# Moving ScalarE's fp32 weight rounding ahead of its PSUM reads in a paired expert loop

## The chip, the cores and the metric

One core of a Trainium2 chip runs the whole program. The metric is the device time of one execution in microseconds (us). The profile times are counted from the first instruction of the profiled execution.

## The reference

Two blocks run one after the other on 256 tokens of width 1024. The first has two hybrid layers; the second has two mixer layers, a dense SwiGLU and, at the end, a mixture of 8 experts with top-2 routing. The change touches only the mixture, cut here to what matters:

```python
D_MODEL, D_FF_EXPERT, N_EXPERTS, TOP_K = 1024, 3584, 8, 2
def swiglu(h, wg, wu, wd):
    return (jax.nn.silu(h @ wg) * (h @ wu)) @ wd
def moe_swiglu(h, w_router, wg, wu, wd):
    xt = h.reshape(-1, D)
    logits = (xt @ w_router).astype(jnp.float32)
    top_v, top_i = lax.top_k(logits, TOP_K)
    gates = jax.nn.softmax(top_v, axis=-1)
    gate = jnp.sum(jax.nn.one_hot(top_i, N_EXPERTS) * gates[..., None], axis=1)
    for e in range(N_EXPERTS):
        y = y + gate[:, e:e + 1] * swiglu(xt, wg[e], wu[e], wd[e])
```

## The kernel before

All weights are fp32. A product is made from reduced-precision pieces: each weight chunk of 1 MB (128 partitions x 4 x 512) is loaded into one of six `raw` buffers, ScalarE rounds it to `whi` (two instructions of 128x1024, in `act_hi_moe`, line 1041), VectorE forms the rest `wlo = raw - whi` (two instructions, `dve_lo_moe`, line 1428), and TensorE multiplies with both. There are four `whi` buffers and three `wlo` buffers, so ScalarE may round chunk i+4 once TensorE is through with chunk i, and VectorE may make `wlo` of chunk i+3 at that same moment. The semaphore `split_used` counts the chunks that TensorE has finished.

The experts are run in four pairs: a heavy job (up to 128 tokens, 3 matmuls of 128x512 for each of 4 blocks, 12 a step, lines 2665 to 2667) and a light job (up to 64 tokens, 8 matmuls a step, lines 2680 and 2681). A step is one weight chunk. A job has 42 steps: gate `g` and value `u` for three column groups of 1024 (four steps each), both for one of 512 (two steps each), then 14 down steps `d`. A pair has 84 steps, in an order written out as a list: `FIRST_ORDER` for pair 0 (twelve heavy steps ahead, then alternating, then twelve light ones), `PAIR_ORDER` for pairs 1 to 3. All five engines walk the same list, and `plan_of` derives from it at which step an extra piece of work is done. Pair 3 stands in a hardware loop that runs once here.

After the last `g` step of a heavy group ScalarE reads the two PSUM banks with Silu (line 1339), one instruction for each bank. The following heavy `u` step of the same group writes the same two banks, so TensorE waits for each bank's Silu there (`heavy_bank_free`). The first bank is complete halfway through the last `g` step, and a semaphore, `h_half_ps`, tells so. After the last light `g` step ScalarE copies two banks to `row_l` (line 1347), and the next light `u` step waits for it (`light_waits`); the light `u` banks are copied likewise (line 1353) for the next light `g` step. In pairs 1 to 3 one light step lies between a heavy group's last `g` step and its first `u` step, and one heavy step between the light ones. In pair 0 the first two groups have no step between.

At the end of a job its result `y` is read by ScalarE (`y_read`, line 1323), its rest is made by VectorE (line 2091), TensorE scatters it back to token order (lines 2629 and 2630, 8 matmuls), and VectorE adds it to `x` (line 2079, two instructions). The heavy scatter stands two steps behind the heavy job's last step, the light scatter in the next pair, behind the step numbered `scat_l`. Each engine runs its instructions in order.

Of the kernel before, what the change touches and what calls it, by code (L numbers as in the profile page):

```python
# [217 lines left out]
def group_cols(q):  # L218

    return slice(q * WIDE, q * WIDE + NC * len(blocks_of(q)))  # L220
# [6 lines left out]
def merged(order):  # L227
# [4 lines left out]

LEAD = 12
FIRST_ORDER = [0] * LEAD + [0, 1] * (len(JOB) - LEAD) + [1] * LEAD
PAIR_ORDER = ([0, 0, 1, 1, 0, 1, 0, 1] + [0, 1] * 4 * (BLOCKS - 2) + [0, 1, 0, 0, 1, 0, 1, 1]
              + [0, 0, 0] + [1, 0] * (len(JOB_DOWN) - 3) + [1, 1, 1])


def plan_of(order, first):

    steps = merged(order)

    def ends(b, which, later=0):
        return {i + later: s.chunk.block for i, s in enumerate(steps)
                if s.b == b and s.chunk.which == which and s.chunk.last}

    def both(which):
        return tuple(ends(b, which) for b in (HEAVY_JOB, LIGHT_JOB))

    up_end = max(max(ends(b, "u")) for b in (HEAVY_JOB, LIGHT_JOB))  # L250
    y_out = {i: b for b in (HEAVY_JOB, LIGHT_JOB) for i in ends(b, "d", 3 if first and b == HEAVY_JOB else 0)}
    gather = {up_end + 5 + r: r for r in range(ROUNDS)}
    scat_h = max(min(y_out) + 2, max(gather) + 2)
    return Plan(steps, both("g"), both("u"), ends(HEAVY_JOB, "u", 2), ends(LIGHT_JOB, "g", 2), ends(LIGHT_JOB, "g", 4),
                ends(LIGHT_JOB, "u", 2), ends(LIGHT_JOB, "u", 4), ends(LIGHT_JOB, "u", 5), y_out, up_end + 1, gather, LEAD if first else 6,
                None if first else 1, scat_h)


FIRST = plan_of(FIRST_ORDER, True)
# [86 lines left out]
def build(nc, A):  # L346

    ctx = ExitStack()
    with ctx:
# [273 lines left out]
        def act_h_of(p):  # L623

            return act_h[:, 4 * (p % 2):4 * (p % 2) + 4, :]

        def in_blocks(bank):

            return bank.rearrange("p (k n) -> p k n", n=PART)

        def h_bank(p, which):

            return acc[:, HEAVY_JOB, p % 2 if p < 2 * WIDE_BLOCKS else "gu".index(which), :]

        def h_tp(q):

            return tp[:, 0:2, :].rearrange("p b n -> p (b n)")[:, 0:NC * len(blocks_of(q))]
# [144 lines left out]
        def first(j):  # L782

            return isinstance(j, int) and j == 0
# [301 lines left out]
        def scalar_program(act):  # L1086
# [207 lines left out]
            nc.scalar.activation(xnhi[:, :, :], xw[:, :, :], ACT.Copy).then_inc(xn_hi, 1)  # L1294
            act.wait_ge(lg_ready, 1)
            nc.scalar.activation(lg[:, :, :], lg[:, :, :], ACT.Exp).then_inc(expl_ready, 1)
            nc.scalar.activation(stat[:, 6:7], con[:, 0:1], ACT.Silu)

            def gathered(n, r, cols):
                act.wait_ge(xg_ps, ROUNDS * n + r + 1)  # L1300
# [16 lines left out]
            def y_read(j, i, b):  # L1317

                act.wait_ge(split_used, number(AT_MOE, i + 1, PER, j))
                if not first(j) or b:  # L1320
                    act.wait_ge(scat_ps, 2 * j + b)
                for h in range(2):
                    nc.scalar.activation(yghi[:, h * NC:(h + 1) * NC], acc[:, b, h, :], ACT.Copy).then_inc(yg_hi, 1)

            def pair(j, plan):
                done = GROUPS * j
                for i in range(PER):
                    if i in plan.y_out:
                        y_read(j, i, plan.y_out[i])
                    if i in plan.gate[HEAVY_JOB]:  # L1330
                        q = plan.gate[HEAVY_JOB][i]
                        if not first(j) or q:
                            act.wait_ge(hT_ps, done + q)
                        for p in blocks_of(q):
                            if p % 2 == 0 and q < WIDE_BLOCKS:
                                act.wait_ge(h_half_ps, 2 * WIDE_BLOCKS * j + 2 * q + 1)
                            else:
                                act.wait_ge(split_used, number(AT_MOE, i + 1, PER, j))
                            nc.scalar.activation(act_h_of(p), in_blocks(h_bank(p, "g")), ACT.Silu).then_inc(hg_silu, 1)
                    if i in plan.gate[LIGHT_JOB]:  # L1340
                        q = plan.gate[LIGHT_JOB][i]
                        act.wait_ge(split_used, number(AT_MOE, i + 1, PER, j))
                        if q:
                            act.wait_ge(luT_ps, done + q)
                        elif not first(j):
                            act.wait_ge(scat_ps, 2 * j)
                        nc.scalar.activation(row_l[:, 0:NC * len(blocks_of(q))], l_banks(q, "g"),
                                             ACT.Copy).then_inc(lg_copied, 1)
                    if i in plan.value[LIGHT_JOB]:
                        q = plan.value[LIGHT_JOB][i]  # L1350
                        act.wait_ge(split_used, number(AT_MOE, i + 1, PER, j))
                        act.wait_ge(lgT_ps, done + q + 1)
                        nc.scalar.activation(row_l[:, 0:NC * len(blocks_of(q))], l_banks(q, "u"),
                                             ACT.Copy).then_inc(lu_copied, 1)

                    act_hi_moe(act, i + HIGH, j)

                    if i in plan.turn_h:
                        q = plan.turn_h[i]
                        act.wait_ge(hT_ps, done + q + 1)  # L1360
                        nc.scalar.activation(ahi2[:, group_cols(q)], h_tp(q), ACT.Copy).then_inc(h_hi, 1)

                    if i in plan.silu_l:
                        q = plan.silu_l[i]
                        act.wait_ge(lgT_ps, done + q + 1)
                        if not first(j) or q:
                            act.wait_ge(l_lo, done + q)
                        nc.scalar.activation(l_act_of(q), l_tp(q, "g"), ACT.Silu).then_inc(l_silu, 1)
                    if i in plan.split_l:
                        q = plan.split_l[i]  # L1370
                        act.wait_ge(l_act, done + q + 1)
                        nc.scalar.activation(l_parts(q)[0], l_blocks(l_act_of(q)), ACT.Copy).then_inc(l_hi, 1)

                    if first(j) and i in LIGHT_GATHER:
                        gathered(1, LIGHT_GATHER[i], (PART, PART + LIGHT))
                    if i == plan.back:
                        act.wait_ge(back_ps, j + 1)
                        nc.scalar.activation(backT[:, :, :, :].rearrange("p b t n -> p (b t n)"), tp[:, 3, :],
                                             ACT.Copy).then_inc(back_ready, 1)
                    if i in plan.gather:  # L1380
                        gathered(j + 2, plan.gather[i], (0, PART + LIGHT))

            for j in range(WRITTEN_OUT):
                if j == WRITTEN_OUT - 1:
# [1495 lines left out]
```

## Time and profile before

| | |
|---|---|
| time, median of 3 runs | 1569.15 us (1568.72 to 1569.84) |
| the profiled execution's own time | 1569.15 us |
| its span, first to last instruction | 1567.3 us |
| TensorE busy | 1512.5 us, 97% |
| VectorE busy | 1278.0 us, 82% |
| ScalarE busy | 1097.2 us, 70% |
| HBM read | 461.27 MB |
| mean granted TensorE clock | 0.987 of full |

TensorE's ends are modelled: a matmul of 512 columns is shown as 0.39 us, while the next starts 0.23 us after it, so the starts of the steps are what is to be read. The mixture of experts begins at about 669 us and takes the rest of the span.

### The profile page before, as it was taken

The numbers are of one execution on the slowest core, as the hardware profiler recorded it, in microseconds if no ns is written. First come the engines' busy times: TensorE is split into PE (matmuls) and PEld (weight loads), VectorE is DVE, ScalarE is ACT, GpSimd is POOL, SyncE is SP. The second block draws the span as 40 slices with busy tenths as digits, with TensorE's granted clock in tenths as the row PEclk, the third lists the DMA queues.
The fourth block names the chain that finished last, engine by engine and source line by source line (L and its number), as shares of the span: only waits on it lengthen the run. The fifth ranks groups of instructions, "written<-read, shape, count | busy, mean of one in ns | idle before, by whom it ended". The sixth has DMA issues, their size and how long they took to land.

```text
span 1567.3 us, 20980 instructions
## 1 busy us (share of the span) xinstructions
PE 1512.5 (97%) x7379; PEld 1258.4 (80%) x7379; DVE 1278.0 (82%) x1519; ACT 1097.2 (70%) x1418; POOL 119.5 (8%) x242
## 2 busy tenths in 40 slices
PE   6999999999999999699999999999999999999996
PEld 5788788888888888588888788888788887788884
DVE  5686585667455456779999999999999999999998
ACT  4665574554444356278888888888788888788887
POOL 3433441202000010100000000000000000000000
PEclk9999999999999999799999999999999999999998
DMA  9545543535546553559999999999999999999996
GB/s 324 210 156 161 175 145 131 188 117 179 188 135 215 188 195 109 193 182 367 402 407 404 404 396 408 401 402 402 394 407 409 397 400 404 388 409 405 400 397 243
DMA packets 153703, 463.70 MB, mean 296 GB/s; under 512 B 7951, under 2 KB 12445, under 8 KB 153469
## 3 DMA queue, kind: packets, MB, share of 16 engines
q1 hardware_dynamic: 150656, 454.85, 77.3%
q0 software_dynamic: 1888, 5.31, 1.3%
q10 hardware_dynamic: 1052, 2.19, 0.4%
q8 instruction: 59, 0.97, 0.3%
q14 instruction: 48, 0.39, 0.1%
HBM read 461.27 MB, written 1.05 MB: 295 GB/s over the span
## 4 chain that ended last, share of the span: by engine, by line
PE 85%; DVE 7%; DMA 3%; issue 2%; DVEq 1%; ACT 1%; SPq 0%; ACTq 0%
PE ps L2665 9%; PE ps L2667 9%; PE ps L2666 9%; PE ps L2197 9%; PE ps L2199 8%; PE ps L2198 8%; PE ps L2680 8%; PE ps L2681 8%; DVE wlo_sb L1428 3%; PE ps L2726 3%; DMA raw_sb<-w_in 2%; PE ps L2615 1%; DMA raw_sb<-moe_wg 1%; PE ps L2775 1%; PE ps L2243 1%
## 5 line engine op out<-in xcount | busy, mean ns | idle before, releaser
L1428 DVE TENSOR_TENSOR wlo_sb<-raw_sb,whi_sb 128x1024 fp32r<-128x1024 f32 x666 | 770.0, 1219 | 33.6 <-PE ps L2667 24.9
L1041 ACT ACTIVATE whi_sb<-raw_sb 128x1024 fp32r<-128x1024 f32 x668 | 661.1, 1053 | 119.6 <-PE ps L2667 90.8
L1419 DVE TENSOR_TENSOR wlo_sb<-raw_sb,whi_sb 128x1024 fp32r<-128x1024 f32 (+2 forms) x198 | 230.2, 1204 | 146.3 <-ACT whi_sb L1032 145.2
L1032 ACT ACTIVATE whi_sb<-raw_sb 128x1024 fp32r<-128x1024 f32 (+2 forms) x198 | 192.2, 1022 | 163.7 <-PE ps L2199 131.4
L2197 PE MATMUL ps<-whi_sb,xlo_sb 128*128 128x512 f32 (+2 forms) x544 | 212.6, 391 | 4.2 <-DVE xlo_sb L1467 3.8
L2199 PE MATMUL ps<-whi_sb,xhi_sb 128*128 128x512 f32 (+2 forms) x544 | 208.3, 383 | 0.0
L2198 PE MATMUL ps<-wlo_sb,xhi_sb 128*128 128x512 f32 (+2 forms) x544 | 208.2, 383 | 0.0
L2665 PE MATMUL ps<-whi_sb,xlo_sb 128*128 128x512 f32 x448 | 178.1, 398 | 5.4 <-DVE wlo_sb L1428 4.5
L2680 PE MATMUL ps<-whi_sb,xhi_sb 128*128 128x512 f32 x448 | 178.8, 399 | 0.0
L2667 PE MATMUL ps<-whi_sb,xhi_sb 128*128 128x512 f32 x448 | 175.2, 391 | 0.0
L2681 PE MATMUL ps<-wlo_sb,xhi_sb 128*128 128x512 f32 x448 | 175.0, 391 | 0.0
L2666 PE MATMUL ps<-wlo_sb,xhi_sb 128*128 128x512 f32 x448 | 174.5, 389 | 0.0
L2197 PEld LDWEIGHTS ps<-whi_sb,xlo_sb 128*128 128x128 f32 x544 | 103.1, 190 | 25.8 <-DVE wlo_sb L1419 4.4
L2199 PEld LDWEIGHTS ps<-whi_sb,xhi_sb 128*128 128x128 f32 x544 | 102.8, 189 | 19.3
L2198 PEld LDWEIGHTS ps<-wlo_sb,xhi_sb 128*128 128x128 f32 x544 | 103.1, 190 | 18.8 <-issue 0.5
L2665 PEld LDWEIGHTS ps<-whi_sb,xlo_sb 128*128 128x128 f32 x448 | 84.2, 188 | 24.6 <-DVE wlo_sb L1428 5.8
L2667 PEld LDWEIGHTS ps<-whi_sb,xhi_sb 128*128 128x128 f32 x448 | 84.1, 188 | 18.6
L2666 PEld LDWEIGHTS ps<-wlo_sb,xhi_sb 128*128 128x128 f32 x448 | 84.2, 188 | 17.0
L2680 PEld LDWEIGHTS ps<-whi_sb,xhi_sb 128*128 128x128 f32 x448 | 84.2, 188 | 17.0
L2681 PEld LDWEIGHTS ps<-wlo_sb,xhi_sb 128*128 128x128 f32 x448 | 84.3, 188 | 16.5
L2680 PE MATMUL ps<-whi_sb,alT_sb 128*128 128x512 f32 x224 | 88.9, 397 | 1.9 <-DVE wlo_sb L1428 1.9
L2665 PE MATMUL ps<-whi_sb,alo_sb 128*128 128x512 f32 x224 | 89.9, 401 | 0.0
(391 smaller groups left out, 2098.6 us busy)
## 6 DMA issues: line engine op xcount, KB each, us to landing
raw_sb<-moe_wg SPq DMA_DIRECT2D x115, 1024.0 KB, 8.5
raw_sb<-moe_wd SPq DMA_DIRECT2D x112, 1024.0 KB, 8.4
raw_sb<-moe_wu SPq DMA_DIRECT2D x110, 1024.0 KB, 8.1
raw_sb<-w_in SPq DMA_DIRECT2D x40, 1024.0 KB, 5.2
raw_sb<-w_out SPq DMA_DIRECT2D x16, 1024.0 KB, 5.0
raw_sb<-ffn_wg SPq DMA_DIRECT2D x10, 1024.0 KB, 5.0
raw_sb<-ffn_wu SPq DMA_DIRECT2D x10, 1024.0 KB, 5.1
raw_sb<-ffn_wd SPq DMA_DIRECT2D x10, 1024.0 KB, 5.1
```

Source lines behind the costliest of these rows:

```text
L1032: nc.scalar.activation(whi[i % SPLIT][:, c:c + k // 2, 0:n], raw[i % RAW][:, c:c + k // 2, 0:n], ACT.Copy).then_inc(hi_ready, 1)
L1041: nc.scalar.activation(whi_moe[i % HIGH][:, c:c + KC // 2, :], moe_raw(i, l)[:, c:c + KC // 2, :], ACT.Copy).then_inc(hi_ready, 1)
L1419: op = V.tensor_tensor(wlo[i % SPLIT][:, c:c + k // 2, 0:n], raw[i % RAW][:, c:c + k // 2, 0:n], whi[i % SPLIT][:, c:c + k // 2, 0:n], ALU ...
L1428: op = V.tensor_tensor(wlo[i % SPLIT][:, c:c + KC // 2, :], moe_raw(i, l)[:, c:c + KC // 2, :], whi_moe[i % HIGH][:, c:c + KC // 2, :], AL ...
L2197: mm(out, lo, whi[i % SPLIT][:, c, 0:chunk.n], start=first, stop=False)
L2198: mm(out, hi, wlo[i % SPLIT][:, c, 0:chunk.n], start=False, stop=False)
L2199: op = mm(out, hi, whi[i % SPLIT][:, c, 0:chunk.n], start=False, stop=last)
L2665: mm(o, lo, whi_moe[i % HIGH][:, w, :], start=first, stop=False)
L2666: mm(o, hi, wlo[i % SPLIT][:, w, :], start=False, stop=False)
L2667: op = mm(o, hi, whi_moe[i % HIGH][:, w, :], start=False, stop=last)
L2680: mm(o, both, whi_moe[i % HIGH][:, w, :], start=first, stop=False)
L2681: op = mm(o, both, wlo[i % SPLIT][:, w, :], start=False, stop=last)
```

## The change

Three things are changed. In ScalarE's program for a pair, the rounding of chunk i+4 is put first in step i, ahead of the Silu and the copies that empty PSUM, and the read of `y` last (but in the looped pair's final step it stays first). The light Silu comes ahead of the light value copy. In pairs 1 to 3 the order of the first steps is heavy, heavy, heavy, light, light, light in place of heavy, heavy, light, light, heavy, light, and the light scatter of the pair before stands behind step 2, not step 1. A one-element Silu that stood ahead of the mixture, behind the Exp of the router, is gone.

```diff
-PAIR_ORDER = ([0, 0, 1, 1, 0, 1, 0, 1] + [0, 1] * 4 * (BLOCKS - 2) + [0, 1, 0, 0, 1, 0, 1, 1]
+PAIR_ORDER = ([0, 0, 0, 1, 1, 1, 0, 1] + [0, 1] * 4 * (BLOCKS - 2) + [0, 1, 0, 0, 1, 0, 1, 1]
...
-                None if first else 1, scat_h)
+                None if first else 2, scat_h)
...
             nc.scalar.activation(lg[:, :, :], lg[:, :, :], ACT.Exp).then_inc(expl_ready, 1)
-            nc.scalar.activation(stat[:, 6:7], con[:, 0:1], ACT.Silu)
...
                 for i in range(PER):
-                    if i in plan.y_out:
+                    y_first = i == PER - 1 and not isinstance(j, int)
+                    if y_first:
                         y_read(j, i, plan.y_out[i])
+
+                    act_hi_moe(act, i + HIGH, j)
+
                     if i in plan.gate[HEAVY_JOB]:
...
+                    if i in plan.turn_h:
...
                     if i in plan.gate[LIGHT_JOB]:
...
+                    if i in plan.silu_l:
...
                     if i in plan.value[LIGHT_JOB]:
...
-                    act_hi_moe(act, i + HIGH, j)
-
-                    if i in plan.turn_h:
...
-                    if i in plan.silu_l:
...
                     if i in plan.gather:
                         gathered(j + 2, plan.gather[i], (0, PART + LIGHT))
+                    if i in plan.y_out and not y_first:
+                        y_read(j, i, plan.y_out[i])
```

ScalarE at the beginning of pair 0, from the Exp of the router on, before. The rows of line 1303 and 1305 fetch the tokens of the heavy job, `whi_sb` is the rounding, `xlo_plain_sb` the heavy Silu of the first group:

```order
L1296 ACTIVATE lg_sb<-lg_sb 128x16
L1297 ACT_TABLE_LOAD
L1297 ACTIVATE stat_sb<-con_sb 128x1
...
L1305 ACTIVATE xlo_sb<-ps 128x2x128
L1041 ACTIVATE whi_sb<-raw_sb 128x1024 x6
L1041 ACTIVATE whi_sb<-ahead_in_alo_sb 128x1024 x2
L1339 ACTIVATE xlo_plain_sb<-ps 128x4x128 x2
L1041 ACTIVATE whi_sb<-ahead_in_alT_sb 128x1024 x2
L1041 ACTIVATE whi_sb<-ahead_in_ahi_sb 128x1024 x2
```

And now, at the same place:

```order
L1296 ACTIVATE lg_sb<-lg_sb 128x16
...
L1304 ACTIVATE xlo_sb<-ps 128x2x128
L1041 ACTIVATE whi_sb<-raw_sb 128x1024 x6
L1041 ACTIVATE whi_sb<-ahead_in_alo_sb 128x1024 x2
L1041 ACTIVATE whi_sb<-ahead_in_alT_sb 128x1024 x2
L1342 ACT_TABLE_LOAD
L1342 ACTIVATE xlo_plain_sb<-ps 128x4x128 x2
L1041 ACTIVATE whi_sb<-ahead_in_ahi_sb 128x1024 x2
```

The rounding of chunk 7 now stands ahead of the two Silus of step 3, and so does the table load, which stood ahead of the mixture.

ScalarE in pair 2 around the second heavy group's Silu (step 22) and the light copies, before (`row_l_sb` by line 1347 is the light `g` copy, by line 1353 the light `u` copy):

```order
L1372 ACTIVATE alT_sb<-actT_l_sb 128x8x64
L1041 ACTIVATE whi_sb<-raw_sb 128x1024 x2
L1339 ACTIVATE xlo_plain_sb<-ps 128x4x128 x2
L1041 ACTIVATE whi_sb<-raw_sb 128x1024 x2
L1347 ACTIVATE row_l_sb<-ps 128x1024
L1041 ACTIVATE whi_sb<-raw_sb 128x1024 x10
L1368 ACTIVATE actT_l_sb<-ps 128x512
L1041 ACTIVATE whi_sb<-raw_sb 128x1024 x6
L1353 ACTIVATE row_l_sb<-ps 128x1024
```

And now:

```order
L1372 ACTIVATE alT_sb<-actT_l_sb 128x8x64
L1041 ACTIVATE whi_sb<-raw_sb 128x1024 x4
L1342 ACTIVATE xlo_plain_sb<-ps 128x4x128 x2
L1041 ACTIVATE whi_sb<-raw_sb 128x1024 x2
L1355 ACTIVATE row_l_sb<-ps 128x1024
L1041 ACTIVATE whi_sb<-raw_sb 128x1024 x8
L1362 ACTIVATE actT_l_sb<-ps 128x512
L1041 ACTIVATE whi_sb<-raw_sb 128x1024 x8
L1367 ACTIVATE row_l_sb<-ps 128x1024
```

The Silus, the light `g` copy and the light `u` copy each stand one rounding (two instructions) later.

VectorE at the passage from pair 0 to pair 1, before: the rest of the light `y` (line 2091), the `wlo` of the first steps, and the light job's addition to `x` (line 2079):

```order
L1428 TENSOR_TENSOR wlo_sb<-raw_sb,whi_sb 128x1024 x10
L2091 TENSOR_TENSOR yglo_sb<-ps,yghi_sb 128x512 x2
L1428 TENSOR_TENSOR wlo_sb<-raw_sb,whi_sb 128x1024 x6
...
L2079 SCALAR_TENSOR_TENSOR x_sb<-ps,gate_sb,x_sb 128x1024
L2079 ISA
L2079 SCALAR_TENSOR_TENSOR x_sb<-ps,gate_sb,x_sb 128x1024
L1428 TENSOR_TENSOR wlo_sb<-raw_sb,whi_sb 128x1024 x22
```

And now:

```order
L1430 TENSOR_TENSOR wlo_sb<-raw_sb,whi_sb 128x1024 x10
L2093 TENSOR_TENSOR yglo_sb<-ps,yghi_sb 128x512 x2
L1430 TENSOR_TENSOR wlo_sb<-raw_sb,whi_sb 128x1024 x8
...
L2081 SCALAR_TENSOR_TENSOR x_sb<-ps,gate_sb,x_sb 128x1024
L2081 ISA
L2081 SCALAR_TENSOR_TENSOR x_sb<-ps,gate_sb,x_sb 128x1024
L1430 TENSOR_TENSOR wlo_sb<-raw_sb,whi_sb 128x1024 x20
```

The `wlo` of step 6 stands ahead of the addition now, not behind it.

## Rows read from the trace of the kernel before

**Rows 1.** Windows: PE, PEld, DVE, ACT, POOL busy (count), clock, DMA share, GB/s.
```profile
1200.00:1400.00 200.00, 197.35 (x938) 163.06 (x936) 193.86 (x182) 168.85 (x194) 0.00 (x0) 1.00 1.02 400
```

**Rows 2.** Waits, 700 to 1568 us: waiter <- releaser: total, times, longest.
```profile
PE ps L2665 <- DVE wlo_sb L1428: 4.5, 4, 1.4
PE ps L2629 <- DVE yglo_sb L2091: 2.4, 2, 1.2
```

**Rows 3.** Timeline of PE, pair 2, first matmuls of steps 21, 23, 24, 25.
```profile
1168.12 0.39 PE L2680 MATMUL ps<-whi_sb,xhi_sb 128*128 128x512 f32 x1
...
1172.65 0.40 PE L2680 MATMUL ps<-whi_sb,xhi_sb 128*128 128x512 f32 x1
...
1174.49 0.39 PE L2665 MATMUL ps<-whi_sb,xlo_sb 128*128 128x512 f32 x1
...
1177.21 0.39 PE L2680 MATMUL ps<-whi_sb,xhi_sb 128*128 128x512 f32 x1
```

**Rows 4.** Timeline of ACT, the same stretch.
```profile
1168.38 2.01 ACT L1041 ACTIVATE whi_sb<-raw_sb 128x1024 fp32r<-128x1024 f32 x2 [0.74 <-PE ps L2667]
...
1172.71 1.06 ACT L1339 ACTIVATE xlo_plain_sb<-ps 128x512 f32<-128x512 f32 x2
...
1175.56 1.01 ACT L1347 ACTIVATE row_l_sb<-ps 128x1024 f32<-128x1024 f32 x1
```

**Rows 5.** Timeline of PE, pair 0: first matmuls of steps 4, 12, 52, 53.
```profile
680.12 0.47 PE L2665 MATMUL ps<-whi_sb,xlo_sb 128*128 128x512 f32 x1
...
705.71 0.58 PE L2615 MATMUL ps<-pick_sb,xnhi_sb 128*128 128x192 f32 x4
...
706.58 0.41 PE L2665 MATMUL ps<-whi_sb,xlo_sb 128*128 128x512 f32 x1
...
808.35 0.40 PE L2665 MATMUL ps<-whi_sb,alo_sb 128*128 128x512 f32 x1
...
811.15 0.40 PE L2680 MATMUL ps<-whi_sb,xhi_sb 128*128 128x512 f32 x1
```

**Rows 6.** Timeline of ACT ahead of pair 0 and in it.
```profile
657.33 1.28 ACT L1297 ACT_TABLE_LOAD   x1
658.62 0.20 ACT L1297 ACTIVATE stat_sb<-con_sb 128x1 f32<-128x1 f32 x1
...
680.17 0.60 ACT L1339 ACTIVATE xlo_plain_sb<-ps 128x512 f32<-128x512 f32 x1 [0.20 <-PE ps L2667]
...
808.68 1.01 ACT L1347 ACTIVATE row_l_sb<-ps 128x1024 f32<-128x1024 f32 x1
```

**Rows 7.** Timeline of PE, passage from pair 1 to pair 2.
```profile
1116.61 0.50 PE L2629 MATMUL ps<-yglo_sb,backT_sb 128*128 128x512 f32 x1 [1.16 <-DVE yglo_sb L2091]
...
1128.33 0.50 PE L2665 MATMUL ps<-whi_sb,xlo_sb 128*128 128x512 f32 x1 [1.35 <-DVE wlo_sb L1428]
...
1136.21 0.39 PE L2680 MATMUL ps<-whi_sb,xhi_sb 128*128 128x512 f32 x1
```

**Rows 8.** Timeline of DVE, the same passage.
```profile
1104.63 1.28 DVE L2091 TENSOR_TENSOR yglo_sb<-ps,yghi_sb 128x512 fp32r<-128x512 f32 x2
...
1116.47 6.89 DVE L1428 TENSOR_TENSOR wlo_sb<-raw_sb,whi_sb 128x1024 fp32r<-128x1024 f32 x6
1123.28 2.47 DVE L2079 SCALAR_TENSOR_TENSOR x_sb<-ps,gate_sb,x_sb 128x1024 f32<-128x1024 f32 x2
...
1144.62 2.36 DVE L1428 TENSOR_TENSOR wlo_sb<-raw_sb,whi_sb 128x1024 fp32r<-128x1024 f32 x2 [0.37 <-PE ps L2681]
```

**Rows 9.** Timeline of ACT, last steps of pair 1.
```profile
1102.35 1.09 ACT L1323 ACTIVATE yghi_sb<-ps 128x512 fp32r<-128x512 f32 x2 [0.27 <-PE ps L2667]
```

**Rows 10.** Timeline of PE early in the program, where the clock fell.
```profile
42.22 1.54 PE L2346 MATMUL ps<-con_sb,P_sb 128*128 128x128 f32 x6 [5.33 <-ACT P_sb L1082]
```

**Rows 11.** Windows around it.
```profile
40.00:45.00 5.00, 2.78 (x10) 2.49 (x11) 2.08 (x4) 4.25 (x7) 0.00 (x0) 0.50 1.05 386
45.00:50.00 5.00, 5.00 (x21) 4.05 (x20) 4.49 (x17) 3.20 (x6) 2.28 (x3) 0.87 1.03 377
```

More of the change, by code:

```diff
@@ L1339, in pair @@
                             nc.scalar.activation(act_h_of(p), in_blocks(h_bank(p, "g")), ACT.Silu).then_inc(hg_silu, 1)
+                    if i in plan.turn_h:
+                        q = plan.turn_h[i]
+                        act.wait_ge(hT_ps, done + q + 1)
+                        nc.scalar.activation(ahi2[:, group_cols(q)], h_tp(q), ACT.Copy).then_inc(h_hi, 1)
                     if i in plan.gate[LIGHT_JOB]:
@@ L1348, in pair @@
                                              ACT.Copy).then_inc(lg_copied, 1)
+                    if i in plan.silu_l:
+                        q = plan.silu_l[i]
+                        act.wait_ge(lgT_ps, done + q + 1)
+                        if not first(j) or q:
+                            act.wait_ge(l_lo, done + q)
+                        nc.scalar.activation(l_act_of(q), l_tp(q, "g"), ACT.Silu).then_inc(l_silu, 1)
                     if i in plan.value[LIGHT_JOB]:
@@ L1354, in pair @@
                                              ACT.Copy).then_inc(lu_copied, 1)
-                    act_hi_moe(act, i + HIGH, j)
-                    if i in plan.turn_h:
-                        q = plan.turn_h[i]
-                        act.wait_ge(hT_ps, done + q + 1)
-                        nc.scalar.activation(ahi2[:, group_cols(q)], h_tp(q), ACT.Copy).then_inc(h_hi, 1)
-                    if i in plan.silu_l:
[L1364 to L1368, printed above, removed]
                     if i in plan.split_l:
```

## The prediction, made before the changed kernel ran

> **What bounds the kernel now.** I read the windows by stage first, then TensorE's waits, then the timelines of the three engines at the places that the change touches. From 669 us on the time is that of the expert loop. There TensorE shows 197.35 of 200 us busy at full clock, VectorE 193.86, ScalarE 168.85, and the DMA engines are at their full share [rows 1]. TensorE is the bound in the middle of a pair: VectorE and ScalarE each wait for it there (0.37 at 1144.62 [rows 8], 0.74 at 1168.38 [rows 4]). Only at the passages between pairs is it the other way: TensorE waits for the light `y` rest in front of the scatter (2.4 us in 2 waits) and for `wlo` (4.5 us in 4) [rows 2]. So little idle time is left to win, and since TensorE has no slack in the middle of a pair, whatever makes it wait there lengthens the run by as much.
>
> **Silu behind the rounding, pairs 1 to 3.** Pair 2's second heavy group stands for six cases (groups 1 and 2 of three pairs). Its last `g` step, 22, ends where the light step 23 begins, at 1172.65; the heavy `u` step 24 begins at 1174.49 and must then have the first bank free [rows 3]. ScalarE gets word of a finished step 0.26 us after the next one has begun (1168.12 to 1168.38 [rows 3, 4]). Before, it had no rounding of chunk 26 to do first, and had read both banks by 1173.77 [rows 4]. Now chunk 26 comes first, and its buffer is free only when step 22 is over: the rounding runs from 1172.91 for about 1.9 (2.01 less an overlap of about 0.1 with what follows; two Silus of 0.60 take 1.06 in a row [rows 4, 6]) to 1174.82. The Silu of bank 0 is done 0.60 later, at 1175.42, so step 24 starts at about 1175.45, not 1174.49: 0.96 late. Bank 1 follows half a microsecond later and is wanted half a step later, no further wait.
>
> The light copy follows the same way: Silus until 1175.78, the rounding of chunk 27 until 1177.7, the copy of 1.01 [rows 4] until 1178.7. Step 25 would be due at 1177.21 + 0.96 = 1178.17, so it waits 0.5. Together 1.5 us; by six, 9.0. The light `u` copy also moves behind a rounding, but there eight transposes and a heavy step stand ahead of the next light `g` step, and the copy would just be in time: 0. Group 0 of these pairs falls into the passage (below), and group 3 uses other banks: 0.
>
> **The same in pair 0.** Group 0 has no light step between. Step 4 began at 680.12 [rows 5]. Now the rounding of chunk 7 starts at about 680.2 and ends at 682.1; then comes the table load, 1.28, which used to run where ScalarE had time [rows 6]; then 0.60 of Silu: 684.0. Cost 3.9. Removing the early load gains nothing, since ScalarE waited for TensorE's gather behind it. Group 1: step 11 ends at 705.71, four of the gather's matmul pairs stand between, step 12 began at 706.58 [rows 5]; now 705.71 + 0.26 + 1.9 + 0.60 = 708.47. Cost 1.9. Group 2 has a light step between and a light copy behind, as in pair 2: 1.5. Two light copies (the light job's third `g` and third `u`) have one heavy step between: ScalarE is free at 808.68, rounds to 810.6, copies to 811.6, and light step 53 was due at 811.15 [rows 5, 6]: 0.5 each. Two narrower cases of this kind I put at 0.5 together. Pair 0: 3.9 + 1.9 + 1.5 + 1.0 + 0.5 = 8.8.
>
> A page of the Trainium skill, ScalarE: Activation LUTs, section What ACT_TABLE_LOAD costs, gives a switch of tables 1283 ns for the load and about 1380 ns more for a drain. The load here takes that 1.28, and the next operation starts 0.01 us behind it with nothing in between, the one ahead of it having ended just before [rows 6]. By the page's full figure the load would cost 1.4 more and the sum would be 1588; I go by the row.
>
> **The passages.** Here the change can gain. A third heavy step covers the wait of 1.16 for the light `y` rest: `wlo` of step 2 is made ahead of it. But VectorE is busy without a break from 1116.47 to 1144.2 [rows 8], at about 2.3 us a step against TensorE's mean of 2.3, and the same pieces are only put in another order: `wlo` of step 6 is now done at 1125.6, the addition of 2.47 then pushes `wlo` of step 7 to 1130.5, exactly where it was. So TensorE, which takes step 6 at about 1125.7 in place of 1128.33, waits 1.7 to 1.8 for step 7 instead. Step 8 can begin at 1132.9 by its `wlo`, and the light step 9 at 1135.8 (by `wlo` at 1135.2 and by a light copy at 1135.7) in place of 1136.21 [rows 7]: 0.4 to 0.5 gained. Against it, the heavy `y` is read behind chunk 84's rounding: from 1104.3, not 1102.35 [rows 9], bank 0 ready at 1104.9 and bank 1 at 1105.4. VectorE wants it at 1104.63 [rows 8] and ends 0.3 later, in a stretch where it is the bound. That leaves 0.1 gained at each of two passages. In pair 0 the heavy `y` is read earlier, so that the passage to pair 1 gains the full 0.5, less 0.3 for this read in the light-only stretch, where it may hold VectorE up. At the very end the same late read costs 0.2. In all 0.2 gained; the bounds are 6.9 gained (all of both waits [rows 2]) and 1.9 by three passages, 5.7, lost (if a whole rounding comes to lie ahead of the heavy `y`). I take 0.2, since the order of VectorE's pieces fixes it.
>
> **Sum.** 9.0 + 8.8 - 0.2 = 17.6. The profiled execution took 1569.15, its span 1567.3, which is also the median of the runs; forecast 1586.8, say 1587. Each of the eleven larger waits may be off by 0.3, and the first by 1: 1583 to 1591 for this case alone.
>
> **Rivals.** (a) The clock falls in the hole of 3.9 us in front of step 4. A hole of 5.33 did so early in the program: the stretch 40 to 45 ran at 0.50 of the clock, the next at 0.87 [rows 10, 11], which is half rate until about 1.3 us into it, some 4 us of dense work at half speed. That would add 2 us: 1589. Against it: the hole is shorter, and the 1.35 and 1.16 of the passages left the clock at full. The Trainium skill, TensorE: Matmul & The Clock Gate, section HAM oscillation, says that an idle wait between bursts of matmuls can bring TensorE back to its low clock; the trace agrees for 5.33 and shows nothing for 3.9. Chance 0.10.
>
> (b) VectorE, not TensorE, sets the pace inside the pairs: 193.86 against 197.35 of 200 [rows 1]. Then the six waits of 1.5 only use up time in which TensorE would have waited for `wlo` later, and what remains is pair 0's 8.8: 1578. Against it: VectorE itself waits for TensorE at 1144.62, before every one of those groups [rows 8]. Chance 0.09.
>
> (c) Faster. The hold-up at the passages goes altogether: both waits are TensorE's, 6.9 us [rows 2], and the third heavy step gives VectorE the 0.9 us more cover per step (a heavy step is 2.72, a light one 1.84 [rows 3]) that it lacks; and the Silus come in time, because a rounding moved ahead costs nothing while ScalarE has 30 us idle in 200 [rows 1]. That gives 1562. It decides from the point where ScalarE has rounding and Silu done within one light step, 1.84 us; by the rows they need 0.26 + 1.9 + 0.60 = 2.76, and the idle time lies ahead of the rounding, not behind it. Chance 0.06.
>
> (d) The change does nothing that counts: ScalarE is a step ahead in a way that I misread, and gains and losses are each under 2 us: 1569. Chance 0.05.
>
> **How the numbers follow.** Forecast 0.70 (1587), (a) 0.10 (1589), (b) 0.09 (1578), (c) 0.06, (d) 0.05. The range reaches from (b) less 1 to (a) plus 4: 1577 to 1593, which leaves out (c), (d) and a tenth for errors of my sums. Slower by over 0.2% (3.1 us, about what a measurement of this kernel can tell from no change): 0.70 + 0.10 + 0.09 = 0.89. Within: 0.05. Faster: 0.06.
>
> **What would show it.** In the profile after, TensorE's waits have a new releaser: ScalarE's Silu in front of the first heavy `u` matmul, six times about 1 us, one of about 3.9 (with the table load in it), one of 1.9; and ScalarE's copy of the light gate in front of the light `u` step, about 0.5 each. The scatter's wait for the `y` rest is gone at all passages, and a wait for `wlo` of about 1.7 stands at step 7, not 6. The clock is 1.00 from 669 to 1540. If the waits for Silu are there, but the run is not longer by their sum, (b) holds; if they are not there, the timing of the rounding against the end of a step was misread.

## The result, and the profile after

The changed kernel takes 1595.16 us (median of 4 runs, 1594.3 to 1595.58) against 1569.49 us before on the same chip (1568.72 to 1570.35): a ratio of 1.0163, with a 95% interval of 1.0145 to 1.018. It is 25.7 us slower. The forecast was 17.6 slower, 1587, with a range that ended at 1593: the sign was right, the size too small. The profiled execution took 1596.01 us, its span 1594.2.

The page shows the same work in more time: VectorE's and ScalarE's busy sums hardly move, TensorE's grows by 11.0 us (part of it where its clock is at half, as told below), and its share falls from 97% to 96%.

```profile
PE 1523.5 (96%) x7379; PEld 1261.2 (79%) x7379; DVE 1279.2 (80%) x1519; ACT 1099.6 (69%) x1417; POOL 120.3 (8%) x242
```

What answers to [rows 2] is TensorE's list of waits from 668 us to the end of the span (waiter, releaser, total, times, longest):

```profile
PE ps L2667 <- ACT xlo_plain_sb L1342: 12.5, 9, 4.2
PE ps L2682 <- DVE wlo_sb L1430: 5.6, 4, 2.1
PE ps L2631 <- DVE yglo_sb L2093: 4.7, 3, 1.7
PE ps L2682 <- ACT row_l_sb L1355: 1.9, 7, 0.4
```

The first line is new: nine waits for the heavy Silu. The fourth is new too, the light gate copy. The second is `wlo` in front of a light matmul. Three of its four waits are that of the passages, now at step 7 and not in the heavy step 6; the fourth and longest, 2.1, stands at step 82 of pair 0. The third has kept its releaser and nearly doubled, and it stands at another place, as the timeline of TensorE shows. The wait at step 82 is not new. The list of before (700 to 1568 us) has one of nearly the same length there, in a line that [rows 2] do not show:

```profile
PE ps L2680 <- DVE wlo_sb L1428: 1.9, 1, 1.9
```

The timeline of TensorE at these places (columns as in [rows 3]; these are first matmuls, all but one behind a hole: 683.16 and 713.24 are steps 4 and 12 of pair 0, 898.24 its light step 82, 1117.79 step 81 of pair 1 (the heavy `y` is complete when it starts), 1123.04, 1347.86 and 1573.16 the heavy `y` scatters at the end of pairs 1, 2 and 3, 1147.58 step 7 of pair 2, 1192.25 and 1195.45 its steps 24 and 25):

```profile
683.16 0.66 PE L2667 MATMUL ps<-whi_sb,xlo_sb 128*128 128x512 f32 x1 [4.16 <-ACT xlo_plain_sb L1342]
...
713.24 0.47 PE L2667 MATMUL ps<-whi_sb,xlo_sb 128*128 128x512 f32 x1 [1.86 <-ACT xlo_plain_sb L1342]
...
898.24 0.68 PE L2682 MATMUL ps<-whi_sb,alT_sb 128*128 128x512 f32 x1 [2.10 <-DVE wlo_sb L1430]
...
1117.79 0.40 PE L2682 MATMUL ps<-whi_sb,alT_sb 128*128 128x512 f32 x1
...
1123.04 0.47 PE L2631 MATMUL ps<-yglo_sb,backT_sb 128*128 128x512 f32 x1 [1.35 <-DVE yglo_sb L2093]
...
1147.58 0.51 PE L2682 MATMUL ps<-whi_sb,xhi_sb 128*128 128x512 f32 x1 [1.45 <-DVE wlo_sb L1430]
...
1192.25 0.47 PE L2667 MATMUL ps<-whi_sb,xlo_sb 128*128 128x512 f32 x1 [0.89 <-ACT xlo_plain_sb L1342]
...
1195.45 0.50 PE L2682 MATMUL ps<-whi_sb,xhi_sb 128*128 128x512 f32 x1 [0.20 <-ACT row_l_sb L1355]
...
1347.86 0.47 PE L2631 MATMUL ps<-yglo_sb,backT_sb 128*128 128x512 f32 x1 [1.72 <-DVE yglo_sb L2093]
...
1573.16 0.47 PE L2631 MATMUL ps<-yglo_sb,backT_sb 128*128 128x512 f32 x1 [1.67 <-DVE yglo_sb L2093]
```

ScalarE's timeline gives the reason at three places: step 4 of pair 0, the end of pair 1, and steps 22 to 25 of pair 2 (the last answers to [rows 4]).

```profile
679.10 2.01 ACT L1041 ACTIVATE whi_sb<-ahead_in_alT_sb 128x1024 fp32r<-128x1024 f32 x2 [0.74 <-PE ps L2669]
681.13 1.28 ACT L1342 ACT_TABLE_LOAD   x1
682.42 1.08 ACT L1342 ACTIVATE xlo_plain_sb<-ps 128x512 f32<-128x512 f32 x2
...
1119.02 2.01 ACT L1041 ACTIVATE whi_sb<-raw_sb 128x1024 fp32r<-128x1024 f32 x2 [0.55 <-DMA raw_sb<-moe_wg]
1120.93 1.06 ACT L1322 ACTIVATE yghi_sb<-ps 128x512 fp32r<-128x512 f32 x2
...
1187.52 4.11 ACT L1041 ACTIVATE whi_sb<-raw_sb 128x1024 fp32r<-128x1024 f32 x4
1191.53 1.06 ACT L1342 ACTIVATE xlo_plain_sb<-ps 128x512 f32<-128x512 f32 x2
1192.48 2.01 ACT L1041 ACTIVATE whi_sb<-raw_sb 128x1024 fp32r<-128x1024 f32 x2
1194.38 1.02 ACT L1355 ACTIVATE row_l_sb<-ps 128x1024 f32<-128x1024 f32 x1
```

At 679 rounding, table load and Silu stand in one row, and step 4 starts at the end of the first Silu. At 1119 the heavy `y` is read behind the rounding of chunk 84, and this rounding first waits for a transfer. The word that step 80 is over is there at 1117.79 + 0.26 = 1118.05 (0.26 as in the prediction); the transfer lands 0.97 later. It holds up the read of `y`, although the two have nothing to do with each other.

The windows around the first two holes and behind the one at 898 (columns as in [rows 1]) show the third thing, the clock:

```profile
680.00:683.16 3.16, 0.00 (x0) 0.03 (x1) 1.79 (x4) 3.13 (x5) 0.00 (x0) 1.00 0.99 394
683.16:685.00 1.84, 1.84 (x5) 1.46 (x6) 0.00 (x0) 0.34 (x1) 0.00 (x0) 0.53 0.02 7
685.00:687.00 2.00, 2.00 (x7) 1.57 (x6) 0.00 (x0) 0.00 (x0) 0.00 (x0) 0.58 0.00 0
...
713.00:715.50 2.50, 2.26 (x7) 1.86 (x8) 0.00 (x0) 0.92 (x4) 0.00 (x0) 0.70 1.02 397
...
898.00:902.00 4.00, 3.76 (x10) 3.01 (x11) 4.00 (x5) 0.42 (x2) 0.00 (x0) 0.57 0.99 357
```

After the hole of 4.16 us TensorE runs at about half rate (its level of 1.2 GHz instead of 2.4) until about 686.7 (a clock of 0.58 from 685 to 687 is half rate for 1.7 us of the two), and again after the hole of 1.86 at 713. A third such stretch follows the hole of 2.10 at 898. The trace before had none in this part of the program, though it has a hole of 1.87 at that same step 82.

**Where the 26.9 us of span went.** I took the start of every step in both traces, both counted from step 0 of pair 0. Up to the last step the extra time is 28.0; step 0 itself came 1.1 us earlier (667.83 against 668.96; over all traces of this study it lies between 667.3 and 669.9, whatever the variant), and from the start of the last step to the end of the span both take 19.1.

| stretch | forecast | trace |
|---|---|---|
| pair 0: step 4 / step 12 / group 2 | 3.9 / 1.9 / 1.5 | 4.2 / 2.0 / 1.7 |
| pair 0: light copies and narrower cases | 1.5 | 1.6 |
| pair 0: steps 5 and 13, clock at half behind the two holes | 0 | 3.2 |
| passage 0 to 1, the third clock stretch in it | -0.2 | +0.5 |
| groups 1 and 2 of pairs 1, 2, 3 | 9.0 | 10.5 |
| passages 1 to 2 and 2 to 3 | -0.1 each | +1.05, +1.4 |
| end | +0.2 | +1.6 |
| rest, steps below 0.2 each | 0 | 0.3 |
| sum | 17.6 | 28.0 |

Three things were missing: the clock (3.2, and about 0.6 in the passage from pair 0: step 83 comes 1.3 later there, and the next step makes up 0.6 of it, as VectorE sets the pace), the heavy `y` (1.34, 1.71 and 1.59 at the last steps of pairs 1, 2 and 3, where 0.3 or 0.2 stood), and about 0.25 in each group. The experiments take these apart, and look at each part of the change alone.

### The profile page after: what moved, and what is told of

It is laid out like the page before. It is cut to its first block, busy times and chain, and to the rows that moved or that the text cites. A ratio compares the mean times of both kernels' runs of the same rounds, so it can differ in the third digit from the quotient of the medians.

```text
span 1594.2 us, 20968 instructions
## 1 busy us (share of the span) xinstructions
PE 1523.5 (96%) x7379; PEld 1261.2 (79%) x7379; DVE 1279.2 (80%) x1519; ACT 1099.6 (69%) x1417; POOL 120.3 (8%) x242
## 3 DMA queue, kind: packets, MB, share of 16 engines
HBM read 461.27 MB, written 1.05 MB: 290 GB/s over the span
## 4 chain that ended last, share of the span: by engine, by line
PE 79%; DVE 7%; ACT 5%; issue 3%; DMA 3%; DVEq 2%; SPq 0%; ACTq 0%
PE ps L2199 8%; PE ps L2667 8%; PE ps L2200 8%; PE ps L2201 8%; PE ps L2669 8%; PE ps L2668 8%; PE ps L2682 7%; PE ps L2683 7%; DVE wlo_sb L1430 4%; ACT whi_sb L1041 3%; PE ps L2728 3%; DMA raw_sb<-w_in 2%; PE ps L2617 1%; PE ps L2245 1%; PE ps L2777 1%
```

## The experiments

Eleven kernels ran, one of them twice, on three chips with runs of the kernel before beside them (medians 1569.42, 1568.60 and 1568.62 us on the three). "In the trace" is the step count of above: extra time against before at the last step of pair 3, counted from the loop's own first step, so that it is free of what lies ahead of the loop.

### The new order alone

The kernel before with the two changed lines of the plan and nothing else, in 3 and (second label) in 5 rounds:

```diff
-PAIR_ORDER = ([0, 0, 1, 1, 0, 1, 0, 1] + ...
+PAIR_ORDER = ([0, 0, 0, 1, 1, 1, 0, 1] + ...
-                None if first else 1, scat_h)
+                None if first else 2, scat_h)
```

> The kernel before with only the new order of the first six steps and the light scatter behind step 2. Theory (VectorE sets the pace at the passages): the waits of 1.16 to 1.25 for the light y rest go, the wait for wlo moves from step 6 to step 7 and grows to about 1.5; net gain 0.3 to 0.5 a passage, 1568 us in all. Rival (both waits are TensorE's own and go): 6.9 us gained, 1562 us.

> The kernel with only the new order of the first steps again, in more rounds, since three left it at 0.9993 (0.9983 to 1.0003). Theory: 0.7, 0.5 and 0.45 us gained at the three passages, ratio 0.999, interval below 1. Rival: no difference, interval around 1.

Measured: 1568.65 us, ratio 0.9993 (0.9983 to 1.0003), and 1567.82 us, ratio 0.9995 (0.9985 to 1.0004). Timeline of TensorE in the first, passage from pair 1 to pair 2, steps 6 and 7:

```profile
1126.03 0.50 PE L2665 MATMUL ps<-whi_sb,xlo_sb 128*128 128x512 f32 x1 [0.17 <-DVE wlo_sb L1428]
...
1130.94 0.50 PE L2680 MATMUL ps<-whi_sb,xhi_sb 128*128 128x512 f32 x1 [1.46 <-DVE wlo_sb L1428]
```

The scatter's wait of 1.16 is gone, and the 1.35 of step 6 [rows 7] has become 0.17; but step 7 waits 1.46 where it did not. The three passages gain 0.7, 0.5 and 0.45 us in the trace, 1.5 with what comes at the end (1.4 in the second trace). So VectorE, busy throughout, sets the passage, and the order of steps mostly moves the wait. The rival of 6.9 gained is refuted. In the time it can't be told from no change.

### One step further in the same direction

Four heavy steps, then four light ones, the light scatter behind step 3:

```diff
-PAIR_ORDER = ([0, 0, 1, 1, 0, 1, 0, 1] + ...
+PAIR_ORDER = ([0, 0, 0, 0, 1, 1, 1, 1] + ...
-                None if first else 1, scat_h)
+                None if first else 3, scat_h)
```

> The kernel before with four heavy and then four light steps at the start of pairs 1 to 3, and the light scatter behind step 3. Theory (VectorE is busy without a break over the passage, so that the order only moves TensorE's wait): the wait comes at a later step and is no shorter in sum; 1568 to 1569 us, as with three. Rival (each further heavy step gives VectorE 0.4 us more time for a wlo): a further 0.4 us a passage, 1567 us.

Measured: 1568.42 us, ratio 0.9996 (0.9987 to 1.0005); in the trace -0.46. Timeline of TensorE in the same passage:

```profile
1129.59 0.66 PE L2764 MATMUL ps<-con_sb,pick_sb 128*128 128x128 f32 x4 [1.21 <-DVE x_sb L2079]
```

Again the wait only changes its name: now the transposes for the way back wait 1.21 for VectorE's light addition. Three orders of one bound engine's work, and the same time.

### The late read of `y` alone

The kernel before with `y` read at the end of ScalarE's step, but for the looped pair's final step:

```diff
-                    if i in plan.y_out:
+                    y_first = i == PER - 1 and not isinstance(j, int)
+                    if y_first:
                         y_read(j, i, plan.y_out[i])
...
+                    if i in plan.y_out and not y_first:
+                        y_read(j, i, plan.y_out[i])
```

> The kernel before with only the read of y moved behind the rounding of chunk i+4. Theory (chunk 84 lands after step 80 has ended, so the rounding waits for a transfer and the heavy y with it): TensorE waits 1.3 to 1.7 us in front of the heavy scatter at passages 1 to 2, 2 to 3 and at the end, 4 to 5 us in all: 1573.5 us. Rival (my forecast's term: only a rounding lies ahead, 0.3 at each): 1570 us.

Measured: 1571.75 us, ratio 1.0015 (1.0005 to 1.0024); in the trace +2.38. That is between the two expectations. The timelines of ScalarE and, in a second fence, of TensorE (step 81 and the heavy scatter of pairs 1 and 2) say why:

```profile
1103.43 2.01 ACT L1041 ACTIVATE whi_sb<-raw_sb 128x1024 fp32r<-128x1024 f32 x2 [0.55 <-DMA raw_sb<-moe_wg]
...
1324.52 2.01 ACT L1041 ACTIVATE whi_sb<-raw_sb 128x1024 fp32r<-128x1024 f32 x2 [0.55 <-DMA raw_sb<-moe_wg]
```

```profile
1103.07 0.40 PE L2683 MATMUL ps<-whi_sb,alT_sb 128*128 128x512 f32 x1
...
1107.46 0.47 PE L2632 MATMUL ps<-yglo_sb,backT_sb 128*128 128x512 f32 x1 [0.49 <-DVE yglo_sb L2094]
...
1323.57 0.40 PE L2683 MATMUL ps<-whi_sb,alT_sb 128*128 128x512 f32 x1
...
1328.55 0.47 PE L2632 MATMUL ps<-yglo_sb,backT_sb 128*128 128x512 f32 x1 [1.08 <-DVE yglo_sb L2094]
```

In pair 1 the rounding starts at 1103.43, 0.10 after the word of step 80 (1103.07 + 0.26), and the scatter waits 0.49. In pair 2 it starts at 1324.52, 0.69 after it (1323.57 + 0.26), and the scatter waits 1.08. The wait is 0.39 for the rounding and, on top, what the transfer is late. In the changed kernel the same holds to 0.01: lateness 0.97, 1.34 and 1.29 by the same rows, waits 1.35, 1.72 and 1.67.

### The late Silu alone

The kernel before with the heavy Silu behind the rounding; the early table load is kept:

```diff
-                    if i in plan.gate[HEAVY_JOB]:
-                        ...
                     act_hi_moe(act, i + HIGH, j)
+                    if i in plan.gate[HEAVY_JOB]:
+                        ...
```

> The kernel before with only the heavy Silu moved behind the rounding; the early table load stays. Theory (every us that TensorE waits in the middle of a pair lengthens the run): 2.9 at step 4, 2.0 at step 12, seven waits of about 1.05 at the first heavy u step, no wait for the light copy, 12.3 us, and up to 3 more if the clock falls behind the first two: 1581 to 1585 us. Rival (VectorE sets the pace inside the pairs, so that the later waits only use up its lead): only pair 0's share, 1574 us.

Measured: 1586.43 us, ratio 1.0109 (1.0092 to 1.0125); in the trace +16.4: step 4 +3.0 and +1.5 for the clock behind it, step 12 +2.0, seven groups at 0.9 to 1.06, and 0.5 to 0.6 in group 0 of pairs 1 to 3. This one move costs 17 us, and the waits lengthen the run by their own length. The rival in which VectorE sets the pace inside the pairs (1574) is refuted. What its timeline and windows show at step 12 I had not expected:

```profile
712.13 0.47 PE L2665 MATMUL ps<-whi_sb,xlo_sb 128*128 128x512 f32 x1 [1.86 <-ACT xlo_plain_sb L1356]
```

```profile
713.00:716.00 3.00, 3.00 (x17) 2.49 (x16) 0.82 (x1) 0.76 (x1) 0.00 (x0) 1.00 1.02 403
```

It is the same hole as at 713.24 after, to the hundredth, and here the clock stays at full.

### The late light copies alone

```diff
+                    act_hi_moe(act, i + HIGH, j)
                     if i in plan.gate[LIGHT_JOB]:
                         ...
                     if i in plan.value[LIGHT_JOB]:
                         ...
-                    act_hi_moe(act, i + HIGH, j)
```

> The kernel before with only the two light copies moved behind the rounding. Theory (as above): a wait of 1.25 us for the light gate copy in seven groups with no Silu wait ahead of it, about 1.0 in group 0 of three pairs, 0.48 three times in pair 0: 13 us, 1582 us. Rival (separate prices, 0.48 a copy): ten times 0.48, 1574 us.

Measured: 1583.97 us, ratio 1.0099 (1.0082 to 1.0116); in the trace +14.7. Timeline of TensorE (step 82 of pair 0, and step 25 of pair 2), and the window behind the first:

```profile
887.95 0.47 PE L2680 MATMUL ps<-whi_sb,alT_sb 128*128 128x512 f32 x1 [1.87 <-DVE wlo_sb L1428]
...
1185.39 0.50 PE L2680 MATMUL ps<-whi_sb,xhi_sb 128*128 128x512 f32 x1 [1.15 <-ACT row_l_sb L1348]
```

```profile
888.00:890.00 2.00, 2.00 (x6) 1.55 (x7) 2.00 (x3) 0.29 (x1) 0.00 (x0) 0.60 0.93 311
```

A copy behind the rounding costs 1.31 a group, and 0.13 at the step behind, when nothing else waits before it (theory 1582, rival 1574). And here a hole of 1.87 that the kernel before has as well, at 886.41, did bring the clock down.

### The table load alone

```diff
-            nc.scalar.activation(stat[:, 6:7], con[:, 0:1], ACT.Silu)
```

> The kernel before without the one-element Silu ahead of the mixture. Theory: the table load of 1.28 us falls between chunk 6's rounding and the first Silu, step 4 is 1.1 us late, nothing is gained before: 1570.5 us. By the Trainium skill, ScalarE: Activation LUTs, section What ACT_TABLE_LOAD costs, a drain of 1380 ns would come on top: 1572 us. Rival (the rounding of chunk 7 takes it up): 1569.3 us.

Measured: 1570.44 us, ratio 1.0013 (1.0003 to 1.0022); in the trace step 4 comes 1.43 later and nothing else changes. Timelines of ScalarE and of TensorE:

```profile
679.33 1.28 ACT L1338 ACT_TABLE_LOAD   x1
680.62 1.09 ACT L1338 ACTIVATE xlo_plain_sb<-ps 128x512 f32<-128x512 f32 x2
```

```profile
681.37 0.47 PE L2664 MATMUL ps<-whi_sb,xlo_sb 128*128 128x512 f32 x1 [1.41 <-ACT xlo_plain_sb L1338]
```

The load costs its 1.28 and about 0.15 around it. The Trainium skill, ScalarE: Activation LUTs, section What ACT_TABLE_LOAD costs, adds about 1380 ns of drain to a switch, which would have given 1572. The rows show none here: no idle time stands in the row of the load, and the Silu starts 0.01 behind it. The time can't tell: it is 1.84 above the kernel before, and its interval reaches from about 0.5 to 3.5.

### The changed kernel with one part taken back

Four kernels start from the changed one: `y` read first in every step; the heavy Silu ahead of the rounding; the early one-element Silu put back; and pair 0 run by ScalarE in its old order, still without the early load.

```diff
-                    y_first = i == PER - 1 and not isinstance(j, int)
-                    if y_first:
+                    if i in plan.y_out:
                         y_read(j, i, plan.y_out[i])
```

> The changed kernel with the read of y put first in its step again. Theory: the waits in front of the heavy scatter (1.35, 1.72, 1.67) go, 4.6 us: 1590.5 us. Rival (VectorE, which stood in front of the same read, has its waits elsewhere and the time is only moved): 1594 to 1595 us.

Measured: 1592.94 us, ratio 1.0146 (1.013 to 1.0163); in the trace +23.1, so 4.9 less than the changed kernel; in the medians, each against the kernel before beside it, it is 2.2 less. That lies between the two expectations, and the two intervals can't tell it from nothing; what the holes cost is read from the trace alone. The holes at the heavy scatters are gone, but for 0.5 at the end. The clock falls at the same three places.

```diff
-                    act_hi_moe(act, i + HIGH, j)
                     if i in plan.gate[HEAVY_JOB]:
                         ...
+                    act_hi_moe(act, i + HIGH, j)
```

> The changed kernel with the heavy Silu put ahead of the rounding again; light copies, y and the missing early table load stay. Theory (what counts is when ScalarE is through with the whole row of work, rounding, rounding, copy): at step 4 only the table load is left, 1.2 us in place of 4.2; step 12 on time; no fall of the clock there; but the light u step behind the copy is now 1.25 us late by itself, in place of 1.05 for the Silu and 0.48 on top, so that each of seven groups gives back only 0.3. In all 12 us back, 1583 us. Rival (the two waits of a group are separate prices, 1.05 and 0.48): seven times 1.05 come back, 1578 us.

Measured: 1584.22 us, ratio 1.0096 (1.0079 to 1.0112). Timeline of TensorE (step 25 of pair 2, and two heavy scatters) and a window, from the slowest of its four executions (1589.82; the others lie at 1583.55 to 1584.54):

```profile
1186.25 0.50 PE L2682 MATMUL ps<-whi_sb,xhi_sb 128*128 128x512 f32 x1 [1.15 <-ACT row_l_sb L1355]
...
1338.63 0.47 PE L2631 MATMUL ps<-yglo_sb,backT_sb 128*128 128x512 f32 x1 [1.96 <-DVE yglo_sb L2093]
...
1565.43 0.77 PE L2631 MATMUL ps<-yglo_sb,backT_sb 128*128 128x512 f32 x1 [2.25 <-DVE yglo_sb L2093]
```

```profile
1340.00:1342.00 2.00, 2.00 (x7) 1.56 (x6) 2.00 (x3) 1.74 (x2) 0.00 (x0) 0.52 1.02 408
```

With the Silus in time, the group still loses 1.31, at the copy. Silu and copy together lose 1.68 (with 0.14 at the step behind), where the one alone loses 1.06 and the other alone 1.44: the first wait delays TensorE, and so gives the copy behind it time. Undoing half of the change therefore gives back less than half. The steps 4 and 12 lose 1.4 (the table) and nothing, and there the clock does not fall. In this execution it fell behind two longer holes for `y` instead, and cost about 1.6 and 1.4 there.

```diff
             nc.scalar.activation(lg[:, :, :], lg[:, :, :], ACT.Exp).then_inc(expl_ready, 1)
+            nc.scalar.activation(stat[:, 6:7], con[:, 0:1], ACT.Silu)
```

> The changed kernel with the one-element Silu back. Theory: the wait in front of step 4 falls from 4.2 to 2.9 us; whether the clock falls behind it is open, since it fell behind a hole of 1.86 in the changed kernel and not behind one of the same length in the kernel with only the heavy Silu moved. 1593.9 us with the same falls, 1592.3 with one fewer. Rival (a hole of under 3 us never lowers the clock by itself, the one at 712 fell only because of the 4.2 ahead): both falls go, 1590.7 us.

Measured: 1591.51 us, ratio 1.0149 (1.0132 to 1.0166); in the trace +22.5. The window around step 12, with its hole of 1.86:

```profile
711.00:715.00 4.00, 3.11 (x15) 2.58 (x16) 0.63 (x2) 1.57 (x6) 0.00 (x0) 1.00 1.00 383
```

The hole at step 4 is 3.0 instead of 4.16, and the clock falls behind it; behind the holes of 1.86 and 2.10 it does not. Of the 5.5 us that the trace gained, 1.15 are the shorter hole, 2.2 the clock (1.6 at step 13, the rest in the passage), 1.6 the heavy `y` and 0.5 the Silu of pair 3's group 1, as the transfers of both were less late here. In the medians, each against the kernel before beside it, it is 2.8.

```diff
-                pair(j, PAIR if j else FIRST)
+                (pair if j else pair_before)(j, PAIR if j else FIRST)
```

> The changed kernel with ScalarE's work of pair 0 alone in the order of before; the early table load stays away. Theory: of the 12.8 us that pair 0 loses, 1.4 for the table load stay; both falls of the clock there go with the holes: 1595.2 - 11.4 = 1583.8 us. Rival (the falls are not tied to the holes, but come once or twice in the loop's first pair anyway): the clock still falls between 670 and 720 us, 1587 us.

Measured: 1583.13 us, ratio 1.01 (1.008 to 1.0121); in the trace +14.0, step 4 +1.4 and no other step of pair 0 changed by 0.2 or more, with the clock at full throughout (expected 1583.8, rival 1587). So ScalarE's new order in pair 0 alone carries half of the loss: 14.0 of 28.0 in the trace, 11.2 of 25.7 in the medians, by 8.0 of waits (9.4 less the table's 1.4), 3.2 of clock in pair 0, and about 0.6 for the third fall in the passage. Another 1.8 or so lie in pairs 1 to 3, whose order is the same in both kernels: transfers at the late roundings were less late (the last steps come 0.9, 1.5 and 0.9 later than before, not 1.3, 1.7 and 1.6, and the Silu wait of pair 3's group 1 is 0.5 shorter). Whether pair 0 shifts these landings or chance does, no run shows.

### The changed kernel without the late landings

Each down chunk is loaded by half, so that the transfers have time in hand. The kernel leaves out half of each down weight chunk, so its output is not the reference's; the engines' instructions are the same:

```diff
             r = ring_at(i, l) % RAW
+            if chunk.which == "d":
+                sp.dma_start(raw[r][:, 0:2, :]..., src(chunk.k0 * PART, PART, chunk.n0, chunk.n))...
+                return
```

> The changed kernel, but each of the 14 down chunks of a job is loaded by half (0.5 MB of 1 MB; the other half of the buffer keeps what it held), so that the transfers of the down phase have slack; all engine work is the same. Theory (the heavy y waits for the rounding of chunk 84, and that for its transfer, one every 2.56 us against a step of 2.3): the waits in front of the heavy scatter fall from 1.35, 1.72, 1.67 to the 0.2 to 0.3 of a rounding alone, about 4 us less, 1591 us. Rival (the rounding's place alone makes them): they stay, 1595 us.

Measured: 1592.59 us, ratio 1.016 (1.014 to 1.0179); in the trace 4.2 less than the changed kernel. In the medians it is 1.7 less, against the kernel before beside each, which the two intervals can't tell from nothing. Timeline of TensorE, the heavy scatters of pairs 1 and 3:

```profile
1121.45 0.47 PE L2635 MATMUL ps<-yglo_sb,backT_sb 128*128 128x512 f32 x1 [0.39 <-DVE yglo_sb L2097]
...
1568.35 0.47 PE L2635 MATMUL ps<-yglo_sb,backT_sb 128*128 128x512 f32 x1 [0.32 <-DVE yglo_sb L2097]
```

ScalarE's roundings now wait for TensorE alone (its list of waits names no transfer), and the heavy scatter waits 0.39, 0.39 and 0.32 where it waited 1.35, 1.72 and 1.67. The rounding itself, ahead of `y`, costs what the forecast gave it; the other 1.0 to 1.4 each is the landing. ScalarE's waits of the changed kernel (from 668 us on) and of the kernel before (from 700) show the same from the other side:

```profile
ACT whi_sb L1041 <- DMA raw_sb<-moe_wd: 5.4, 11, 0.8
ACT whi_sb L1041 <- DMA raw_sb<-moe_wg: 3.7, 6, 1.8
```

```profile
ACT whi_sb L1041 <- DMA raw_sb<-moe_wg: 4.5, 11, 0.6
ACT whi_sb L1041 <- DMA raw_sb<-moe_wd: 0.8, 3, 0.3
```

The waits for the down weights went from 0.8 to 5.4 us. At the end of pair 1 four roundings in a row started about 2.55 us apart, each about 0.54 after ScalarE was free: 1 MiB in 2.55 us is 411 GB/s, near the 394 to 408 that the windows show at a full DMA share. Why the landings lie later against the steps than before was not taken apart.

## Why the prediction was right or wrong

**What bounds the kernel, right.** TensorE has no slack in the middle of a pair: each of the nine Silu waits lengthened the run by itself, alone and combined. Rival (b), 1578, is refuted by the two experiments that move the Silu or the copies alone.

**Groups 1 and 2 of pairs 1 to 3, mechanism right, size a little small.** Forecast 0.96 + 0.5, measured 1.05 + 0.48 + 0.14 in pairs 1 and 2. The rounding went as forecast, with its overlap of 0.1: it ended at 1187.52 + 4.11 = 1191.63, and the Silu had begun at 1191.53. What was short is the way from the Silu to the matmul: 1191.53 + 0.60 = 1192.13, and step 24 started at 1192.25, where I had put 0.03 between them. The 0.14, at the step behind the copy, had no term. In pair 3's group 1 it was 1.42 + 0.64, as the rounding there waited 0.61 for a transfer. By six this is 1.5 more than forecast. Group 0 at nothing was nearly right for the changed kernel, whose steps 9 and 10 lose 0.5, 0.2 and 0.1 against the new order alone; the late Silu alone, with the old order, pays 0.5 to 0.6 there, so it is the new order that covers most of it.

**Pair 0, waits right, clock missed.** Step 4: 4.17 for 3.9; step 12: 2.02 for 1.9; the rest 3.2 for 3.0. The cost of the table load was right to 0.15. The failing step is the clock: the sum has no term for it, and rival (a), which has one, got a chance of 0.10, one place and 2 us. The clock fell at three places, for 1.6, 1.6 and, in the passage, 0.6 in the end. The 3.9 us of my sum lie between a hole of 5.33 that had brought the clock down [rows 10, 11] and the 1.35 of the passages that had not, and nearer to the first; 0.10 was too little. And I asked it of the first hole alone, not of the 1.9 that my own sum put at step 12. The nearest row for that one I had overlooked: the 1.87 at step 82 of pair 0, in the line that [rows 2] leave out, left the clock at full before. (With it the waits at the passages are 8.8 us, not 6.9.) It would have spoken for full clock at step 12, where the clock fell all the same.

**The passages, gain right, loss missed.** The mechanism (VectorE bound, the wait moved from step 6 to step 7) came as described: 1.45 and 1.52 at step 7 where 1.7 was said, about 0.5 gained with the order alone. The scatter's wait did not go: the light one's did, and the heavy one's came in its place. The step that failed is "the heavy `y` is read behind chunk 84's rounding: from 1104.3": a term of 0.3 and 0.2, where 1.3 to 1.7 were measured. The rounding alone costs 0.39, close to it; the rest is that chunk 84 had not landed. My bound of 1.9 was there, and I took the low end because the order of VectorE's pieces was fixed, which says nothing of the transfer. The rows had a sign of it: at a DMA share of 1.02 [rows 1] no landing has time in hand, and a PSUM read put behind a step that waits for one inherits that wait. That the clock would be 1.00 from 669 to 1540 failed as well.

**The sum.** 17.6 forecast, 28.0 in the trace: the clock 3.2 in pair 0 and about 0.6 in the passage to pair 1, `y` 3.8, the groups 1.5, pair 0's waits 0.6, other steps the rest. In the medians 25.7. The range was made from the terms that I knew, with nothing for clock and `y` together, and 1593 lay 2 us below the time.

**What stays open.** Whether a hole brings the clock down. In the loop, up to its last steps, holes of 3.0 to 4.16 did so in all five traces that have one; holes of 1.72 and less in none. Between 1.86 and 2.25 both happen, for the same hole at the same length: the 1.86 at step 12 brought it down in three traces and not in two, the 1.86 to 2.13 at step 82 of pair 0 in four and not in ten. The three traces with 4.16 at step 4 have all three falls, the two with 3.0 have only the first; whether one leads to the other no run isolated. An earlier fall in the loop is not needed: the late light copies alone have one behind 1.87, and the kernel with the Silu put back one behind 1.96, with none before it. The Trainium skill, TensorE: Matmul & The Clock Gate, section HAM oscillation, holds idle waits between bursts responsible; the long hole agrees in each trace, the short ones only at times.

## What to carry to other kernels

On an engine that works in order, what empties PSUM for the bound engine goes ahead of work that is a few steps early anyway: roundings put ahead of a Silu and a copy cost 1.7 us a group, and where a rounding waits for a transfer, the lateness of the transfer is paid on top, one for one. When you put a price on a new hole in TensorE's stream, add what the clock loses behind it, for every hole and not the longest alone. Waits behind one another are not additive, and a wait that comes from another engine being full is moved and not removed by a new order of steps; so ask of every wait that goes which one is next.

## What the runs showed of the hardware

The granted clock can fall behind a hole of under 2 us in an otherwise full stream (0.60 in the window behind 1.87 us), and the same hole may leave it at full in the next kernel, as here, before the change, behind its 1.87 us hole:

```profile
884.00:888.00 4.00, 2.13 (x10) 1.45 (x9) 4.00 (x4) 3.13 (x4) 0.00 (x0) 1.00 1.04 400
```

Such a fall costs about 1.6 us where TensorE sets the pace, and about 0.6 in the end in the passage, where VectorE does. Two falls, about 3 us, are also about half of what one execution lies above the others of its kernel (1589.82 against 1583.55 to 1584.54); the others left no trace to compare with, so the rest is open. A load of ScalarE's table took 1.28 us, and the next instruction started 0.01 behind it. None of the variants beats the kernel before by what can be measured; the new order alone comes nearest (ratios 0.9993 and 0.9995, with 1 inside both intervals).
